# Prompt attention scores of a query block issued as one step, its two maps alternating per 512 keys on the two row halves of TensorE

## The chip, the cores and the metric

The kernel runs on one core of a Trainium2 chip. The metric is device time in microseconds (us), the median of three runs. Times taken from the trace are those of one profiled execution. The engines are TensorE (PE, with its weight loads shown apart as PEld), VectorE (DVE), ScalarE (ACT), GpSimd (POOL) and SyncE (SP, which issues the DMAs). Each has its own instruction stream, and they wait for each other on semaphores.

## What is computed

Two layers of a streaming encoder. Each normalises x (1024 prompt rows, 8 x 16 sample rows), projects it with one combined weight, runs two kinds of attention, gates, projects and adds. The change touches the attention of the prompt rows only:

```python
def diff_attn_block(q, k, v, q_pos, k_pos, lam):        # 4 heads, two maps m of 64 dims, v of 128 dims
    s = jnp.einsum('bqhmd,bkhmd->mbhqk', q, k).astype(jnp.float32) * (HEAD_DIM ** -0.5)
    mask = (k_pos[None, :] // CHUNK) <= (q_pos[:, None] // CHUNK)
    p = jax.nn.softmax(jnp.where(mask, s, NEG_INF), axis=-1)
    w = p[0] - lam * p[1]
    return jnp.einsum('bhqk,bkhe->bqhe', w.astype(v.dtype), v)

def sb_attn_block(q, k, v, q_pos, k_pos):               # 8 heads of 64 dims, strictly causal
    z = jnp.einsum('bqhd,bkhd->bhqk', q, k).astype(jnp.float32) * (HEAD_DIM ** -0.5)
    mask = k_pos[None, :] < q_pos[:, None]
    log_fail = jnp.where(mask, jax.nn.log_sigmoid(-z), 0.0)
    after = lax.cumsum(log_fail, axis=3, reverse=True) - log_fail
    a = jnp.where(mask, jnp.exp(jax.nn.log_sigmoid(z) + after), 0.0)
    return jnp.einsum('bhqk,bkhd->bqhd', a.astype(v.dtype), v)
```

Query block qb (128 rows) sees keys 0 to (qb + 1) x 128.

## The kernel before

Each layer runs three phases one after the other: the projection phase (tensors named A_, with the attention of the sample rows woven in), the prompt attention (B_), and the merge (D_); a final normalisation (E_) follows. Phases are separated by a barrier, so a microsecond on the path of the prompt attention is a microsecond of the kernel unless something inside that phase hides it. The prompt attention lies at about 930 to 1330 us (layer 0) and 2535 to 2940 us (layer 1).

In that phase one pass `h` handles one differential-attention head and two stick-breaking heads. It has 16 items n: items 0 to 7 are the eight query blocks of the differential head, whose "maps" m = 0, 1 are the head's two softmax maps; items 8 to 15 are the query blocks of the stick-breaking pair, whose "maps" are the two heads. There are four passes in each layer, eight in all, so 128 items, 64 of each kind. A map's queries and keys lie on 64 of the 128 partitions (map 0 on partitions 0 to 63, map 1 on 64 to 127), so its matmuls use one half of the rows of the PE array.

The scores of both maps live in one PSUM tensor `B_sc` of shape [128, 2, 1024], which is single-buffered: item n + 1 writes where item n was read. The order of the work is a list, `attention_steps`, from which each engine takes its own steps in that order. For a differential item n the steps are:

- scores (PE, L805): one matmul for each 512 keys or the rest of them, 1 for each map up to qb = 3 and 2 from qb = 4. Each shows as two records in the trace (float32). It waits until `s_free` says that this map of item n - 1 was read, and its last matmul raises `qk_done`.
- max (DVE): a small memset of the masked corner (L914) and a row reduction (L915) for each map, after `qk_done`.
- functions (ACT, L866): exp of each map, with its row sum (ACTIVATION_READ_ACCUMULATOR); it waits for that map's maximum and raises `s_free`.
- weights (DVE): reciprocal (L926), a small product (L927), and the combination of both maps (L929).
- the transposes of the weights (PE, L784), copied to SBUF alternately by ACT (L850) and DVE (L901); values (PE, L826); out (DVE, L950).

A stick-breaking item has no max; its functions are two sigmoids for each map (ACT L872, L873), then two maskings on POOL (L877), a scan (DVE L941) and a product (DVE L942) for each map. Its first sigmoid of a map overwrites `B_fun`, so it also waits for that map's product of item n - 1.

What ties the scores to the rest are these two lines:

```python
pe.wait_ge(S["s_free"], h * (2 * ITEMS) + (2 * n + m - 1))
...
dve.wait_ge(S["qk_done"], h * (2 * ITEMS) + (2 * n + m + 1))
```

For map 0 PE waits until map 0 of item n - 1 was read, for map 1 until map 1 of it was. On PE the scores of item n + 1 stand after the transposes of item n - 1 and before the values of item n - 1.

Of the kernel before, what the change touches and what calls it, by code (L numbers as in the profile page):

```python
# [15 lines left out]
P = 128  # L16
# [7 lines left out]
NP_T = SEQ // P  # L24
# [588 lines left out]
ITEMS = 2 * NP_T  # L613
# [3 lines left out]
def attention_steps():  # L617

    steps, r = [], 0

    def add(*step):
        steps.append(step)

    def rounds(kind, *what):
        nonlocal r
        add(kind, *what, r)
        r += 1  # L630

    def merged(*lists):


        total = max(len(x) for x in lists)
        for k in range(total):
            for x in lists:
                for call in x[k * len(x) // total:(k + 1) * len(x) // total]:
                    call[0](*call[1:])

    def slice_in(a):
        return [(rounds, "slice_t", a, which, half) for which in range(2) for half in range(2)]

    def scores(n, m):
        add("scores", n, m)
        if n < NP_T:
            add("max", n, m)

    def values(n):
        add("values", n)  # L650
        add("out", n)

    merged(slice_in(0))
    for m in range(2):
        scores(0, m)
        add("functions", 0, m)
    for n in range(ITEMS):
        if n == NP_T - 1:
            merged(slice_in(1))
        add("weights", n)  # L660
        if n + 1 < ITEMS:
            for m in range(2):
                scores(n + 1, m)
                add("functions", n + 1, m)
        if n:
            values(n - 1)
        merged([(rounds, "prob_t", n, u, j) for u in range(1 if n < NP_T else 2) for j in range((n % NP_T + 4) // 4)])
    values(ITEMS - 1)
    return steps, r


def phase_attention(nc, l, dram, const):
    scope, sbuf, psum = open_scope(nc, l)
    HD = HEAD_DIM
# [6 lines left out]
    with scope:  # L681
# [3 lines left out]
        S = {n: scope.enter_context(nc.semaphore(f"B{l}_{n}")) for n in names}  # L685
# [3 lines left out]
        qkt = [sbuf("B_qt", [P, SEQ]), sbuf("B_kt", [P, SEQ])]  # L689
# [7 lines left out]
        sc = psum("B_sc", [P, 2, SEQ])  # L697
# [16 lines left out]
        def turned(eng, h, r):  # L714

            eng.wait_ge(S["turned"], h * ROUNDS + (r + 1))

        def copied_one(eng, h, r):
            n = NTH[r] + 1 if r >= 0 else NTH[r] + 1 - COPIES[COPIER[r % ROUNDS]]
            eng.wait_ge(F[COPIER[r % ROUNDS]], h * COPIES[COPIER[r % ROUNDS]] + n)  # L720
# [10 lines left out]
        with nc.Block() as block:  # L731

            @block.sync
            def _(sp):
                def load_slice(h, dst, src, sem):
                    cols = slice(h * P - P, h * P)
                    sp.dma_start(dst[:, :, :], src[0:SEQ, cols].rearrange("(t p) c -> p t c", p=P)).then_inc(sem, 16)

                def load_queries_keys(h, a):
                    load_slice(h, nat[0], dram["q_da" if a == 0 else "q_sb"], S["nat_q"])  # L740
                    load_slice(h, nat[1], dram["k_da" if a == 0 else "k_sb"][l], S["nat_k"])

                def body(h, last):
                    for step in STEPS:
                        kind = step[0]
                        if kind == "scores" and step[1:] == (0, 0):

                            turned(sp, h, last_slice[0])
                            load_queries_keys(h, 1)
                            sp.wait_ge(S["pv_done"], h * ITEMS)  # L750
                            load_slice(h, nat_v[1], dram["v_sb"][l], v_nat_sems[1])
                        elif kind == "scores" and step[1:] == (NP_T, 0) and not last:
                            turned(sp, h, last_slice[1])
                            load_queries_keys(h + 1, 0)
                        elif kind == "out":
                            n = step[1]
                            dst = dram["o_da" if n < NP_T else "o_sb"]
                            qb = n % NP_T
                            cols = slice(h * P - P, h * P)
                            sp.wait_ge(S["o_ready"], h * ITEMS + (n + 1))  # L760
                            sp.dma_start(dst[qb * P:(qb + 1) * P, cols], o_st[:, n % 4, :]).then_inc(S[f"ost{n % 4}"], 16)
                            if n == NP_T - 1 and not last:

                                sp.wait_ge(S["pv_done"], h * ITEMS + NP_T)
                                load_slice(h + 1, nat_v[0], dram["v_da"][l], v_nat_sems[0])
                load_queries_keys(1, 0)
                load_slice(1, nat_v[0], dram["v_da"][l], v_nat_sems[0])
                for h in range(1, NC):
                    body(h, False)
                body(NC, True)  # L770
                for s in range(4):
                    sp.wait_ge(S[f"ost{s}"], 16 * (NC + 1) * ITEMS // 4)

            @block.tensor
            def _(pe):
                for h in range(1, NC + 1):

                    def bank_free(r):

                        copied_one(pe, h, r - 2)  # L780

                    def transpose_round(r, blocks):
                        for j, block_ in enumerate(blocks):
                            last = nc.tensor.transpose(tr[:, r % 2, j * P:(j + 1) * P], block_, ident[:, :])  # L784
                        last.then_inc(S["turned"], 1)

                    for step in STEPS:
                        kind, r = step[0], step[-1]
                        if kind == "slice_t":
                            _, a, which, half, r = step  # L790
                            bank_free(r)
                            if half == 0:
                                pe.wait_ge(S["nat_q" if which == 0 else "nat_k"], h * 32 + 16 * (a + 1))
                            transpose_round(r, [nat[which][:, half * 4 + j, :] for j in range(4)])
                        elif kind == "scores":
                            _, n, m = step
                            a, qb = n // NP_T, n % NP_T
                            keys = (qb + 1) * P
                            if (qb, m) == (0, 0):
                                copied(pe, h, last_slice[a])  # L800

                            pe.wait_ge(S["s_free"], h * (2 * ITEMS) + (2 * n + m - 1))
                            for c in range(0, keys, BLK):
                                e = min(keys, c + BLK)
                                last = nc.tensor.matmul(sc[:, m, c:e], qkt[0][m * HD:(m + 1) * HD, qb * P:(qb + 1) * P],  # L805
                                                 qkt[1][m * HD:(m + 1) * HD, c:e], start=True, stop=True)
                            last.then_inc(S["qk_done"], 1)
                        elif kind == "prob_t":
                            _, n, u, j, r = step
                            if j == 0:  # L810

                                pe.wait_ge(S["weights_ready"], h * (2 * ITEMS) + (2 * n + (2 if n < NP_T else u + 1)))
                            bank_free(r)
                            transpose_round(r, [ew[n % 2][:, u, t * P:(t + 1) * P] for t in range(4 * j, min(4 * j + 4, n % NP_T + 1))])
                        elif kind == "values":
                            n = step[1]
                            a, qb = n // NP_T, n % NP_T
                            copied(pe, h, last_prob[n])

                            pe.wait_ge(S["o_ready"], h * ITEMS + n)  # L820
                            if qb == 0:
                                pe.wait_ge(v_nat_sems[a], h * 16 + 16)
                            for u in range(a + 1):
                                cols = slice(0, P) if a == 0 else slice(u * HD, (u + 1) * HD)
                                for j in range(qb + 1):
                                    last = nc.tensor.matmul(ov[:, cols], wt[:, u, j * P:(j + 1) * P], nat_v[a][:, j, cols],  # L826
                                                            start=(j == 0), stop=(j == qb))
                            last.then_inc(S["pv_done"], 1)
# [571 lines left out]
```

## Time and profile before

| | |
|---|---|
| median of three runs | 3247.28 us (3239.22 to 3249.94) |
| the profiled execution | 3244.39 us, span 3242.6 us |
| mean granted TensorE clock (1 is full speed) | 0.912 |
| PE busy | 2774.6 us, 86% |
| DVE busy | 1599.5 us, 49% |
| ACT busy | 890.7 us, 27% |
| scores of the prompt (L805), PE busy | 257.9 us in 768 records |

The span is the time from the first to the last instruction; some 2 us lie around it. A busy share is an average over phases with different limits, so it doesn't say what bounds the prompt attention; the timeline of that phase does. In a timeline, equal neighbouring instructions of one engine are merged into one row, whose start and length are those of the whole group, and whose brackets give the idle time ahead of it and what ended that.

### The profile page before, as it was taken

To read this page: it belongs to the slowest core of one execution; us is meant where nothing else is said; L and a number is where in the kernel's file an instruction comes from. 1 tells how busy PE (TensorE), PEld (TensorE's weight loads), DVE (VectorE), ACT (ScalarE), POOL (GpSimd) and SP (SyncE) were. 2 spreads that over 40 slices of the span, in tenths; PEclk is the share of its full clock that TensorE was granted. 3 is DMA by queue.
4 is the path that set the end of the run, shared out by engine and by line. 5 is a ranking of instruction groups with operands and counts; after the bars stand their busy time and mean duration, and the time that the engine had idled before them with its cause. 6 is when DMAs were issued, how large, how long until landed. Compare 5 with 4: busy or idle time off the path is not lost. (4 is left out here: it accounts for less than half of the span.)

```text
span 3242.6 us, 50812 instructions
## 1 busy us (share of the span) xinstructions
PE 2774.6 (86%) x21040; PEld 2118.6 (65%) x21040; DVE 1599.5 (49%) x2127; ACT 890.7 (27%) x1535; POOL 114.0 (4%) x260
## 2 busy tenths in 40 slices
PE   3989999999978888689868999999999787886995
PEld 2867676767755556568657676776777555565784
DVE  3644345443236766664256244445241566765543
ACT  2122222222224444321031222222222334443101
POOL 0000000000001110100000000000000001110000
PEclk9989999999987988789989999999999878986998
DMA  6278787677421111253344687866673211113434
GB/s 221 94 243 282 258 293 260 206 246 250 140 64 49 31 51 29 85 176 126 108 161 163 226 281 256 303 221 233 207 248 109 74 28 48 32 32 127 156 129 169
DMA packets 315462, 519.94 MB, mean 160 GB/s; under 512 B 40224, under 2 KB 111008, under 8 KB 315168
## 3 DMA queue, kind: packets, MB, share of 16 engines
q1 hardware_dynamic: 315248, 516.89, 47.4%
q8 instruction: 158, 2.59, 0.3%
q14 instruction: 56, 0.46, 0.0%
HBM read 436.58 MB, written 84.93 MB: 161 GB/s over the span
## 5 line engine op out<-in xcount | busy, mean ns | idle before, releaser
L335 PE MATMUL A_acc<-A_w_hi,A_ht_hi 128*128 128x512 f32 x1728 | 719.7, 416 | 40.1 <-DVE A_w_lo L540 20.5
L335 PE MATMUL A_acc<-A_w_lo,A_ht_hi 128*128 128x512 f32 x1728 | 683.6, 396 | 0.0
L335 PE MATMUL A_acc<-A_w_hi,A_ht_lo 128*128 128x512 f32 x1728 | 683.2, 395 | 0.0
L335 PEld LDWEIGHTS A_acc<-A_w_hi,A_ht_hi 128*128 128x128 f32 x1728 | 330.3, 191 | 136.5 <-issue 27.8
L335 PEld LDWEIGHTS A_acc<-A_w_hi,A_ht_lo 128*128 128x128 f32 x1728 | 329.8, 191 | 74.0
L335 PEld LDWEIGHTS A_acc<-A_w_lo,A_ht_hi 128*128 128x128 f32 x1728 | 331.1, 192 | 57.7
L555 DVE STREAM_TRANSPOSE A_kt<-A_kt 128x2048 f32<-128x2048 f32 x128 | 293.2, 2302 | 85.5 <-DMA A_kt<-in_cache_da_k 73.1
L805 PE MATMUL B_sc<-B_kt,B_qt 64*128 64x512 f32 (+3 forms) x768 | 257.9, 637 | 49.1 <-ACT B_ew L866 31.7
L826 PEld LDWEIGHTS B_ov<-B_nat_v,B_wt 128*128 128x128 f32 x1728 | 241.2, 222 | 86.2 <-issue 61.0
L826 PE MATMUL B_ov<-B_nat_v,B_wt 128*128 128x64 f32 (+1 forms) x1728 | 264.2, 313 | 13.3 <-ACT B_wt L850 9.7
L440 ACT ACTIVATE A_stage<-A_acc 128x512 f32<-128x512 f32 x180 | 107.2, 596 | 416.0 <-PE A_acc L335 283.3
L784 PE MATMUL B_tr<-ident,B_ew 128*128 128x128 f32 x864 | 152.4, 314 | 76.9 <-ACT B_wt L850 61.7
L540 DVE TENSOR_TENSOR A_w_lo<-A_w_raw,A_w_hi 128x1024 fp32r<-128x1024 f32 x96 | 116.5, 1221 | 203.3 <-ACT A_w_hi L432 202.5
L805 PEld LDWEIGHTS B_sc<-B_kt,B_qt 64*128 64x128 f32 x768 | 121.2, 228 | 133.2 <-issue 67.8
L784 PEld LDWEIGHTS B_tr<-ident,B_ew 128*128 128x128 f32 x864 | 116.5, 165 | 98.1 <-issue 69.5
L482 ACT ACTIVATE A_pt<-A_tr 128x512 f32<-128x512 f32 x128 | 76.3, 596 | 363.5 <-PE A_tr L377 363.5
L941 DVE TENSOR_TENSOR_SCAN B_surv<-B_fun 128x255 f32<-128x255 f32 (+7 forms) x128 | 173.5, 1356 | 1.0 <-POOL B_ew L877 0.2
L432 ACT ACTIVATE A_w_hi<-A_w_raw 128x1024 fp32r<-128x1024 f32 x96 | 100.9, 1058 | 251.7 <-DMA A_w_raw<-in_w_in 136.2
L394 PE MATMUL A_ov<-A_v,A_pt 128*32 128x128 f32 x4096 | 140.4, 278 | 23.1 <-ACT A_pt L482 22.4
L394 PEld LDWEIGHTS A_ov<-A_v,A_pt 128*32 128x32 f32 x4096 | 105.4, 110 | 71.2 <-issue 45.1
L354 PE MATMUL A_csc<-A_kt,A_qkt 32*32 32x512 f32 x4096 | 143.7, 597 | 1.6 <-issue 1.5
L877 POOL TENSOR_SCALAR_AFFINE_SELECT B_fun<-B_fun 128x128 f32<-128x128 f32 x128 | 46.4, 362 | 2804.4 <-ACT B_fun L872 2803.8
(132 smaller groups left out, 3216.1 us busy)
## 6 DMA issues: line engine op xcount, KB each, us to landing
A_kt<-in_cache_da_k SPq DMA_DIRECT2D x64, 1024.0 KB, 11.1
A_v<-in_cache_da_v SPq DMA_DIRECT2D x64, 1024.0 KB, 6.3
A_kt<-in_cache_sb_k SPq DMA_DIRECT2D x64, 1024.0 KB, 11.4
A_v<-in_cache_sb_v SPq DMA_DIRECT2D x64, 1024.0 KB, 5.8
A_w_raw<-in_w_in SPq DMA_DIRECT2D x96, 512.0 KB, 4.7
tmp_gates<-A_stage SPq DMA_DIRECT2D x72, 256.0 KB, 4.6
D_gate<-tmp_gates SPq DMA_DIRECT2D x72, 256.0 KB, 3.6
D_w_raw<-in_w_merge SPq DMA_DIRECT2D x32, 512.0 KB, 5.7
```

What stands on the lines that cost most here:

```text
L335: last = nc.tensor.matmul(acc[:, n % 2, :], h[:, k, rows], w[:, slot, cols], start=(k == 0 and j == 0), stop=(k == KC - 1 and j == 2))
L354: last = nc.tensor.matmul(csc[32 * c:32 * c + 32, b, :], qkt[quad, 0, o:o + 32], kt[quad, :, o:o + 32], start=(d == 0), stop=(d == 3))
L394: last = nc.tensor.matmul(ov[32 * c:32 * c + 32, 0:P], pt[:, slot, j, 32 * c:32 * c + 32], v_in[:, slot, j, c * P:(c + 1) * P], start=Fals ...
L432: nc.scalar.activation(w_hi[:, n % WSLOTS, :], w_raw[:, n % 2, :], ACT.Copy).then_inc(S["w_hi_done"], 1)
L440: ins = nc.scalar.activation(stage[:, n % 2, :], acc[:, n % 2, :], ACT.Sigmoid if gate else ACT.Copy)
L482: nc.scalar.activation(pt[:, (r - 1) % 2, :, :], tr[:, :].rearrange("p (j c) -> p j c", j=PIECE), ACT.Copy)\
L540: nc.vector.tensor_tensor(w_lo[:, n % WSLOTS, :], w_raw[:, n % 2, :], w_hi[:, n % WSLOTS, :].bitcast(F32), ALU.subtract).then_inc(S["w_lo_ ...
L555: nc.vector.transpose(keys, keys).then_inc(S["key_turned"], 1)
L784: last = nc.tensor.transpose(tr[:, r % 2, j * P:(j + 1) * P], block_, ident[:, :])
L805: last = nc.tensor.matmul(sc[:, m, c:e], qkt[0][m * HD:(m + 1) * HD, qb * P:(qb + 1) * P], qkt[1][m * HD:(m + 1) * HD, c:e], start=True, s ...
L826: last = nc.tensor.matmul(ov[:, cols], wt[:, u, j * P:(j + 1) * P], nat_v[a][:, j, cols], start=(j == 0), stop=(j == qb))
L941: step_(nc.vector.tensor_tensor_scan(out_, in_, in_, 1.0, ALU.mult, ALU.bypass))
```

## The change

`scores(n, m)` becomes one step `scores(n)` for both maps. PE waits once, for the count that stood before map 1, and then issues the matmuls of both maps, alternating after each block of up to 512 keys. The last of them raises `qk_done` by 2, so both maps are announced together. The two max steps follow the scores step, and both functions steps follow these; no other engine's waits are changed.

```diff
-    def scores(n, m):
-        add("scores", n, m)
+    def scores(n):
+        add("scores", n)
         if n < NP_T:
-            add("max", n, m)
+            for m in range(2):
+                add("max", n, m)
...
         if n + 1 < ITEMS:
+            scores(n + 1)
             for m in range(2):
-                scores(n + 1, m)
                 add("functions", n + 1, m)
...
-            pe.wait_ge(S["s_free"], h * (2 * ITEMS) + (2 * n + m - 1))
+            pe.wait_ge(S["s_free"], h * (2 * ITEMS) + 2 * n)
             for c in range(0, keys, BLK):
                 e = min(keys, c + BLK)
-                last = nc.tensor.matmul(sc[:, m, c:e], qkt[0][m * HD:(m + 1) * HD, qb * P:(qb + 1) * P],
-                                 qkt[1][m * HD:(m + 1) * HD, c:e], start=True, stop=True)
-            last.then_inc(S["qk_done"], 1)
+                for m in range(2):
+                    last = nc.tensor.matmul(sc[:, m, c:e], qkt[0][m * HD:(m + 1) * HD, qb * P:(qb + 1) * P],
+                                     qkt[1][m * HD:(m + 1) * HD, c:e], start=True, stop=True)
+            last.then_inc(S["qk_done"], 2)
```

On PE, in the first pass of layer 0 around query block 5 of the differential head, the rows before were these (B_ew: weights being transposed into B_tr; B_ov: the product with the values; a matmul's shape is partitions x columns written):

```order
L784 MATMUL B_tr<-ident,B_ew 128x128 [waits B0_f_v,B0_weights_ready]
L784 MATMUL B_tr<-ident,B_ew 128x128 x3
L805 MATMUL B_sc<-B_kt,B_qt 128x512 [waits B0_s_free]
L805 MATMUL B_sc<-B_kt,B_qt 128x256
L805 MATMUL B_sc<-B_kt,B_qt 128x512 [waits B0_s_free]
L805 MATMUL B_sc<-B_kt,B_qt 128x256
L826 MATMUL B_ov<-B_nat_v,B_wt 128x128 [waits B0_o_ready,B0_f_v,B0_f_a]
L826 MATMUL B_ov<-B_nat_v,B_wt 128x128 x3
```

and in the changed kernel, at the same place:

```order
L785 MATMUL B_tr<-ident,B_ew 128x128 [waits B0_f_v,B0_weights_ready]
L785 MATMUL B_tr<-ident,B_ew 128x128 x3
L807 MATMUL B_sc<-B_kt,B_qt 128x512 [waits B0_s_free]
L807 MATMUL B_sc<-B_kt,B_qt 128x512
L807 MATMUL B_sc<-B_kt,B_qt 128x256 x2
L828 MATMUL B_ov<-B_nat_v,B_wt 128x128 [waits B0_o_ready,B0_f_v,B0_f_a]
L828 MATMUL B_ov<-B_nat_v,B_wt 128x128 x3
```

The second wait is gone, the first now asks for both maps, and the 512-key blocks of both maps stand ahead of both 256-key blocks. Transposes and values around them stay. In the same pass, query block 3 had one block for each map:

```order
L805 MATMUL B_sc<-B_kt,B_qt 128x512 [waits B0_s_free] x2
L826 MATMUL B_ov<-B_nat_v,B_wt 128x128 [waits B0_o_ready,B0_f_v,B0_f_a]
L826 MATMUL B_ov<-B_nat_v,B_wt 128x128
```

and has in the changed kernel:

```order
L807 MATMUL B_sc<-B_kt,B_qt 128x512 [waits B0_s_free]
L807 MATMUL B_sc<-B_kt,B_qt 128x512
L828 MATMUL B_ov<-B_nat_v,B_wt 128x128 [waits B0_o_ready,B0_f_v,B0_f_a]
L828 MATMUL B_ov<-B_nat_v,B_wt 128x128
```

Here the order of the matmuls is the same, and only the waits differ. DVE, ACT, POOL and SP have the same number of rows in the same order as before.

## Rows read from the trace of the kernel before

**Rows 1.** The source view of L805: what PE and PEld waited for (us, times)

```profile
  ACT B_ew L866: 77.9, 91
```

**Rows 2.** The waits of all engines: us in total, times, longest

```profile
ACT B_ew L866 <- DVE B_stats L915: 129.9, 55, 3.0
```

**Rows 3.** Timeline of a differential head, PE: scores of query blocks 0 to 7

```profile
1147.22 0.80 PE L805 MATMUL B_sc<-B_kt,B_qt 64*128 64x128 f32 x4 [0.90 <-issue]
1150.39 1.57 PE L805 MATMUL B_sc<-B_kt,B_qt 64*128 64x256 f32 x4 [2.37 <-ACT B_ew L866]
...
1152.97 2.16 PE L805 MATMUL B_sc<-B_kt,B_qt 64*128 64x384 f32 x4 [0.61 <-ACT B_ew L866]
...
1156.22 2.72 PE L805 MATMUL B_sc<-B_kt,B_qt 64*128 64x512 f32 x4
...
1160.66 2.75 PE L805 MATMUL B_sc<-B_kt,B_qt 64*128 64x512 f32 x8
...
1165.25 2.47 PE L805 MATMUL B_sc<-B_kt,B_qt 64*128 64x512 f32 x8
...
1169.80 2.82 PE L805 MATMUL B_sc<-B_kt,B_qt 64*128 64x512 f32 x8 [0.44 <-ACT B_ew L866]
...
1174.85 3.16 PE L805 MATMUL B_sc<-B_kt,B_qt 64*128 64x512 f32 x8 [0.28 <-ACT B_ew L866]
```

**Rows 4.** The same stretch, DVE: first memset of each query block, map 0

```profile
1148.07 0.11 DVE L914 MEMSET B_sc<- 64x64 f32 x1 [0.95 <-PE B_sc L805]
...
1151.69 0.11 DVE L914 MEMSET B_sc<- 64x64 f32 x1
...
1154.70 0.11 DVE L914 MEMSET B_sc<- 64x64 f32 x1 [0.23 <-PE B_sc L805]
...
1158.37 0.11 DVE L914 MEMSET B_sc<- 64x64 f32 x1 [0.38 <-PE B_sc L805]
...
1163.25 0.11 DVE L914 MEMSET B_sc<- 64x64 f32 x1 [1.07 <-PE B_sc L805]
...
1167.56 0.11 DVE L914 MEMSET B_sc<- 64x64 f32 x1
...
1172.37 0.11 DVE L914 MEMSET B_sc<- 64x64 f32 x1
...
1177.69 0.11 DVE L914 MEMSET B_sc<- 64x64 f32 x1
```

**Rows 5.** One turn on ACT, query block 5: both exps, the last row sum

```profile
1168.75 0.90 ACT L866 ACTIVATE B_ew<-B_sc,B_stats 128x768 f32<-128x768 f32 x1 [2.64 <-DVE B_stats L915]
...
1169.80 0.90 ACT L866 ACTIVATE B_ew<-B_sc,B_stats 128x768 f32<-128x768 f32 x1
1170.60 0.19 ACT L866 ACTIVATION_READ_ACCUMULATOR B_ew<-B_sc,B_stats 128x1 f32 x1
```

**Rows 6.** The same turn on DVE: weights of query blocks 4 and 5

```profile
1166.67 0.89 DVE L929 SCALAR_TENSOR_TENSOR B_ew<-B_ew,B_stats 128x640 f32<-128x640 f32 x1
...
1171.35 1.02 DVE L929 SCALAR_TENSOR_TENSOR B_ew<-B_ew,B_stats 128x768 f32<-128x768 f32 x1
```

**Rows 7.** Timeline of a stick-breaking pair, query block 5's scores and neighbours

```profile
1097.98 2.30 PE L805 MATMUL B_sc<-B_kt,B_qt 64*128 64x512 f32 x8
...
1100.40 0.83 DVE L942 TENSOR_TENSOR B_ew<-B_surv,B_ew 128x640 f32<-128x640 f32 x1
...
1101.31 0.81 ACT L872 ACTIVATE B_fun<-B_sc 128x768 f32<-128x768 f32 x1 [2.15 <-DVE B_ew L942]
```

**Rows 8.** The same pair, query block 7's scores, both maps free beforehand

```profile
1115.29 1.99 PE L805 MATMUL B_sc<-B_kt,B_qt 64*128 64x512 f32 x8
```

**Rows 9.** Windows: us, busy PE, PEld, DVE, ACT, POOL (x), PEclk, DMA, GB/s

```profile
1147.23:1164.29 17.06, 14.08 (x40) 8.66 (x41) 10.62 (x34) 6.67 (x19) 0.00 (x0) 0.50 0.38 101
1164.30:1181.00 16.70, 15.20 (x80) 9.74 (x78) 14.75 (x31) 8.65 (x17) 0.00 (x0) 1.00 0.04 12
```

**Rows 10.** Timeline of another differential head, PE: scores of query block 4

```profile
1055.14 1.60 PE L805 MATMUL B_sc<-B_kt,B_qt 64*128 64x512 f32 x8
```

More of the change, by code:

```diff
@@ L653, in attention_steps @@
     merged(slice_in(0))
+    scores(0)
     for m in range(2):
-        scores(0, m)
         add("functions", 0, m)
@@ L745, in body @@
                         kind = step[0]
-                        if kind == "scores" and step[1:] == (0, 0):
+                        if kind == "scores" and step[1] == 0:
                             turned(sp, h, last_slice[0])
@@ L751, in body @@
                             load_slice(h, nat_v[1], dram["v_sb"][l], v_nat_sems[1])
-                        elif kind == "scores" and step[1:] == (NP_T, 0) and not last:
+                        elif kind == "scores" and step[1] == NP_T and not last:
                             turned(sp, h, last_slice[1])
@@ L795, in _ @@
                         elif kind == "scores":
-                            _, n, m = step
+                            n = step[1]
                             a, qb = n // NP_T, n % NP_T
                             keys = (qb + 1) * P
-                            if (qb, m) == (0, 0):
+                            if qb == 0:
                                 copied(pe, h, last_slice[a])
-                            pe.wait_ge(S["s_free"], h * (2 * ITEMS) + (2 * n + m - 1))
+                            pe.wait_ge(S["s_free"], h * (2 * ITEMS) + 2 * n)
                             for c in range(0, keys, BLK):
                                 e = min(keys, c + BLK)
-                                last = nc.tensor.matmul(sc[:, m, c:e], qkt[0][m * HD:(m + 1) * HD, qb * P:(qb + 1) * P],
-                                                 qkt[1][m * HD:(m + 1) * HD, c:e], start=True, stop=True)
-                            last.then_inc(S["qk_done"], 1)
+                                for m in range(2):
+                                    last = nc.tensor.matmul(sc[:, m, c:e], qkt[0][m * HD:(m + 1) * HD, qb * P:(qb + 1) * P],
+                                                     qkt[1][m * HD:(m + 1) * HD, c:e], start=True, stop=True)
+                            last.then_inc(S["qk_done"], 2)
                         elif kind == "prob_t":
```

## The prediction

> **What bounds the kernel now.** The change touches only the prompt attention, so I read that phase alone: first what the scores wait for, then who waits for what, then the timeline of one differential head beside one stick-breaking pair.
>
> The scores wait mainly for ACT's exp of the item before: 77.9 us in 91 waits [rows 1]. B_sc is single-buffered, so PE can't write scores before exp has read the old ones. ACT in turn waits 129.9 us for DVE's row maxima [rows 2]. In a differential head the engines thus form a ring. One turn, from query block 4 to 5: DVE's weights end at 1166.67 + 0.89 = 1167.56 [rows 6], and at that very time the first memset of block 5 starts [rows 4]. Then come the reduction of map 0, exp of map 0 at 1168.75, exp of map 1 at 1169.80, its row sum ending at 1170.79 [rows 5], the weights of block 5, ending at 1172.37 [rows 6], and again a memset in the same instant [rows 4]. DVE and ACT alternate without a gap; PE's scores slip in beside them. Map 0's scores start after exp of map 0 (PE at 1169.80, released by ACT [rows 3]) while ACT still does exp of map 1, and are there when DVE has finished its weights. This early start is what keeps PE out of the ring.
>
> In the small blocks the cover is already gone: DVE waits for PE before the memset of map 0, by 0.23, 0.38 and 1.07 us at query blocks 2, 3 and 4 [rows 4]. So in this half of a head any later announcement of map 0 moves the whole ring.
>
> A stick-breaking item is different. At query block 5 the scores of both maps end at 1097.98 + 2.30 = 1100.28, but the sigmoid that reads them can't start before DVE's product, which ends at 1101.23; it starts at 1101.31 [rows 7]. Scores have 0.95 us to spare there.
>
> **The change, part by part.**
>
> *The wait.* PE now waits for both maps of item n - 1, the count that map 1 waited for before. Map 1's scores start when they did, relative to exp of map 1. Map 0's start moves back to the same moment. This costs nothing by itself on PE: what is queued behind (the values, then the transposes) stood behind map 1's scores before as well.
>
> *The announcement.* DVE's memset of map 0 was released at the end of map 0's matmuls, now at the end of the pair. The end of the pair stays where it was, if map 0 running beside map 1 doesn't slow it. That it doesn't is seen by comparing two rows. Query block 6's pair ends at 1172.62, and its map 1 was free only when exp of map 1 was done, at 1170.79 [rows 3, 5]: 896 columns of one map took at most 1.83 us. Where both maps were free beforehand, 2 x 1024 columns took 1.99 us [rows 8]; one map after the other, at 1.83 us for 896, they would take 4.2. So the two row halves already run in step, without the new order.
>
> The cost at a query block is then: end of the pair, plus the time from there to a released memset, less the start of the memset before. From rows 3 and 4, for blocks 1 to 7:
>
> - block 1: 1151.96 - 1151.69 = 0.27
> - block 2: 1155.13 - 1154.70 = 0.43
> - block 3: 1158.94 - 1158.37 = 0.57
> - block 4: 1163.41 - 1163.25 = 0.16
> - block 5: 1167.72 - 1167.56 = 0.16
> - block 6: 1172.62 - 1172.37 = 0.25
> - block 7: 1178.01 - 1177.69 = 0.32
>
> Sum 2.16 us. The release: at block 0, where both maps run in step, the memset starts at 1148.07, 0.05 us after the pair's end at 1148.02 [rows 3, 4]. It was released by map 0's end, which is a little earlier, so 0.05 is the lower bound; I take 0.07, and 0.10 as the upper. Seven times 0.07 is 0.49, so 2.65 us for a head. Block 0 adds a few hundredths, which I leave out.
>
> Nothing absorbs it. The delay enters before the memset and passes through the reduction, exp of map 0, exp of map 1, the weights and back; exp of map 1 also releases the next pair, so the next block loses its own amount again. Even at block 4, where PE came late to the scores (1.07 us of DVE's waiting), map 1 was held by exp of map 1, so that wait doesn't shrink. The heads repeat to within a few hundredths except where the clock differs. Eight heads: 8 x 2.65 = **21.2 us**; with the bounds of the release, 20 to 23.
>
> *The stick-breaking items.* The pair's end stays, and the sigmoid has 0.95 us to spare at block 5. Where scores and sigmoid nearly touch, both maps already ran together. I take 0; a reason for a gain I see none, and for a loss only the clock.
>
> *The order of the blocks.* It only matters from query block 4 on, and only if both maps are free and the chip would otherwise finish map 0 first. Eight records in 1.99 us [rows 8] and in 1.60 us [rows 10] say that it doesn't finish map 0 first, since by the rate above each of the two maps fills nearly all of that time. I take 0; bounds -2 us (a quarter of a microsecond at block 4 in eight heads, an estimate from the 1.60) and 0.
>
> The Trainium skill ("TensorE: Matmul & The Clock Gate", Part 3) says that matmuls on different row groups overlap, but also that they are a strict FIFO, "no reordering". By that rule the old order should have run map 0's second block ahead of map 1's first. Rows 8 speak against the strict form, and the measurement decides; its consequence is the third rival below.
>
> *The clock.* The granted clock is 0.50 from query block 0 through 4 of the head shown, then 1.00 [rows 9]: 1.2 and then 2.4 GHz. In three of the eight heads it is full already at block 4, where the pair takes 1.60 us [rows 10] against 2.75 [rows 3], 1.15 us less. The change spreads the same PE work over a longer turn (about 15% longer at blocks 1 to 3: 0.34, 0.50 and 0.64 us on turns of 2.58, 3.25 and 4.44, from start to start [rows 3]), so I expect a later rise rather than an earlier one: in the three heads block 4 falls to half clock, 3 x 1.15 = 3.5 us, and a little of block 5 in some, together **+4 us**. Bounds: 0, if the rise stays; and +18, if every head loses block 4 and also block 5 (a price for that is not in the trace; I use block 4's: 3.5 + 8 x 1.15 = 12.7, and 1.4 times that for the larger block).
>
> Sum: 21.2 + 0 + 0 + 4 = +25 us on the profiled execution's 3244.4, that is 3269.6. That execution lies 2.9 us under the median of its three runs, 3247.3; from the median the sum gives 3272.5. I say **3272**.
>
> **The rivals.**
>
> 1. *The clock falls back further* (chance 0.12). The ring with longer idle stretches on PE stays at 1.2 GHz through blocks 4 to 6. For it: at blocks 1 to 3 PE is busy most of the time and is still at half clock [rows 9]. Against it: from block 5 on PE had the full clock without a break. Price: 21 + 18 to 30 more, about 3290.
> 2. *Not slower: both maps in step bring the full clock earlier* (chance 0.05). If the paired start on an idle array raised the clock from query block 1 on, the ring would be shorter at blocks 1 to 4, where DVE waits for PE. The price from rows: the pairs less what map 1 trailed are 1.30, 1.73 and 2.15 us at blocks 1 to 3; half of them is 2.6 us a head, and block 4 gives 1.15 in the five heads at half clock: 21 + 6 = 27 us. Against 21 of loss that gives some 3242, no change to be measured. It decides from the full clock at block 1 in nearly all heads. Against it: the work in a turn is the same and the turn longer.
> 3. *The old order did keep the maps apart* (chance 0.03). Then alternating would shorten pairs at blocks 4 to 7 where both maps are free. In the ring this is block 4 only: at most 1 us a head, so 3272 - 8 = 3264. At blocks 5 to 7 map 1 is held by exp and now map 0 too, so nothing is won. This is what the strict order in the Trainium skill ("TensorE: Matmul & The Clock Gate", Part 3) would lead to.
> 4. *The change shows nothing, or a small gain* (0.03), because something I read as bound has slack: 3247 or a little under.
> 5. The forecast itself: 0.77, with 3262 to 3282 as its own range.
>
> **How the numbers follow.** The lower end, 3257, takes the bound of 20 us, no clock loss, and 10 us for the scatter of runs and passes (the three runs span 3239 to 3250); the upper, 3288, takes 23 + 18. Below lie rivals 2 and 4, above half of rival 1: some 0.15 in all. About 0.3%, 10 us, can be told from no change. Slower by more than that: the forecast, rivals 1 and 3, 0.92. Within: most of rivals 2 and 4, 0.06. Faster: 0.02.
>
> **What the changed profile would show.** Right: the memset of map 0 always bracketed by a wait for B_sc at blocks 2 to 7, about 0.2 to 0.6 us longer than before; the pairs of a differential head 1.6 to 2.1 us long at blocks 5 to 7 instead of 2.47 to 3.16, starting when exp of map 1 is done; ACT's wait for the maxima up by about 20 us; a head of eight items some 2.7 us longer; stick-breaking stretches unchanged. Wrong: pairs as long as before, or stick-breaking stretches that change by more than a microsecond, or full clock at block 1.

## The result and the profile after

The changed kernel takes 3270.07 us (median of four runs, 3265.56 to 3273.27) against 3248.61 (3239.22 to 3255.76) for the kernel before: the ratio is 1.0067, 95% interval 1.0038 to 1.0095. It is slower by 21.5 us. The profiled execution took 3265.56 us with a span of 3263.8, so 21.2 us more than the span before.

From the waits of the changed kernel, the row that answers to [rows 2] and the two on the scores (us in total, times, longest):

```profile
ACT B_ew L868 <- DVE B_stats L917: 156.7, 56, 3.3
...
PE B_sc L807 <- ACT B_ew L868: 85.1, 56, 2.8
...
DVE B_sc L916 <- PE B_sc L807: 40.8, 61, 1.3
```

ACT's wait for the maxima grew from 129.9 to 156.7 us, by 26.8. DVE waits for the scores 40.8 us in 61 waits, where the kernel before has 16.8 us in 29 (source view of L805). The timeline of the third differential head, the one of [rows 3] and [rows 4], shows where. PE, the pairs of query blocks 0 to 7:

```profile
1152.74 0.49 PE L807 MATMUL B_sc<-B_kt,B_qt 64*128 64x128 f32 x4 [0.90 <-issue]
1155.98 1.22 PE L807 MATMUL B_sc<-B_kt,B_qt 64*128 64x256 f32 x4 [2.75 <-ACT B_ew L868]
...
1159.10 1.65 PE L807 MATMUL B_sc<-B_kt,B_qt 64*128 64x384 f32 x4 [1.49 <-ACT B_ew L868]
...
1163.01 2.08 PE L807 MATMUL B_sc<-B_kt,B_qt 64*128 64x512 f32 x4 [1.11 <-ACT B_ew L868]
...
1167.73 2.50 PE L807 MATMUL B_sc<-B_kt,B_qt 64*128 64x512 f32 x8 [0.84 <-ACT B_ew L868]
...
1173.24 1.56 PE L807 MATMUL B_sc<-B_kt,B_qt 64*128 64x512 f32 x8 [0.58 <-ACT B_ew L868]
...
1178.19 1.77 PE L807 MATMUL B_sc<-B_kt,B_qt 64*128 64x512 f32 x8 [1.75 <-ACT B_ew L868]
...
1183.72 1.99 PE L807 MATMUL B_sc<-B_kt,B_qt 64*128 64x512 f32 x8 [1.79 <-ACT B_ew L868]
```

and DVE, the first memset of blocks 0, 2, 6 and 7, with the weights ahead of the last:

```profile
1153.31 0.11 DVE L916 MEMSET B_sc<- 64x64 f32 x1 [0.68 <-PE B_sc L807]
...
1160.84 0.11 DVE L916 MEMSET B_sc<- 64x64 f32 x1 [0.75 <-PE B_sc L807]
...
1180.05 0.11 DVE L916 MEMSET B_sc<- 64x64 f32 x1 [0.34 <-PE B_sc L807]
...
1184.22 1.15 DVE L931 SCALAR_TENSOR_TENSOR B_ew<-B_ew,B_stats 128x896 f32<-128x896 f32 x1
1185.80 0.11 DVE L916 MEMSET B_sc<- 64x64 f32 x1 [0.42 <-PE B_sc L807]
```

Read the last two rows against [rows 3, 4]. At block 7 the pair on PE is shorter, 1.99 us instead of 3.16, and PE looks better for it. But it starts when exp of map 1 is done, not exp of map 0, and ends at 1185.71. The weights are done at 1185.37. The memset that followed the weights at once before now starts at 1185.80, 0.42 us after them by its bracket. At block 2 the same wait was 0.23 and is 0.75. Each block hands its delay on: from the first memset of block 0 to that of block 7 this head took 29.62 us (1148.07 to 1177.69) and now takes 32.49.

Below, "differential stretch" is this interval, from the first memset of block 0 to the first memset of block 7 of one head, read from the two memsets' rows of the trace, and "stick-breaking stretch" is from the start of a pair's first scan to the end of its last.

### The profile page after: what moved, and what is told of

It is laid out like the page before. It is cut to its first block and busy times, and to the rows that moved or that the text cites. A ratio compares the mean times of both kernels' runs of the same rounds, so it can differ in the third digit from the quotient of the medians.

```text
span 3263.8 us, 50812 instructions
## 1 busy us (share of the span) xinstructions
PE 2728.9 (84%) x21040; PEld 2079.6 (64%) x21040; DVE 1597.9 (49%) x2127; ACT 890.2 (27%) x1535; POOL 113.8 (3%) x260
## 5 line engine op out<-in xcount | busy, mean ns | idle before, releaser
L807 PE MATMUL B_sc<-B_kt,B_qt 64*128 64x512 f32 (+3 forms) x768 | 208.5, 658 | 116.6 <-ACT B_ew L868 85.1
L828 PE MATMUL B_ov<-B_nat_v,B_wt 128*128 128x64 f32 (+1 forms) x1728 | 269.5, 317 | 14.1 <-ACT B_wt L852 10.6
L807 PEld LDWEIGHTS B_sc<-B_kt,B_qt 64*128 64x128 f32 x768 | 80.5, 234 | 194.0 <-ACT B_ew L868 101.7
```

## Experiments

### One part of the change at a time

**The joint wait alone.** Map 0's blocks again stand ahead of map 1's, and each map is announced by its own last matmul. Only the wait for both maps stays.

```diff
                             pe.wait_ge(S["s_free"], h * (2 * ITEMS) + 2 * n)
-                            for c in range(0, keys, BLK):
-                                e = min(keys, c + BLK)
-                                for m in range(2):
+                            for m in range(2):
+                                for c in range(0, keys, BLK):
+                                    e = min(keys, c + BLK)
                                     last = nc.tensor.matmul(...)
-                            last.then_inc(S["qk_done"], 2)
+                                last.then_inc(S["qk_done"], 1)
```

> The changed kernel with the joint wait kept, but map 0's matmuls ahead of map 1's and each map announced by its own last matmul. Late-start theory (both maps start when exp of map 1 is done, and run in step, so separate announcements come within some 0.05 us of each other): the cost stays nearly whole, 3244 + 22 = about 3266 to 3272, ratio to before 1.006 to 1.008, a differential stretch (first memset of query block 0 to that of query block 7) of about 32.4 us against 29.6. Announcement theory (it is the common announcement alone that costs): back to before, ratio 1.000, stretch 29.6 us.

Measured: 3274.52 us, ratio 1.0084 (1.0066 to 1.0103). The differential stretches are 32.36 or 32.37 us in seven heads and 31.21 in the one with full clock from block 4. Block 7's pair, with map 0's blocks listed first:

```profile
1186.08 1.99 PE L807 MATMUL B_sc<-B_kt,B_qt 64*128 64x512 f32 x8 [1.77 <-ACT B_ew L868]
```

Its length is that of the alternating order, 1.99 us. The joint wait costs the whole amount by itself. Both maps run in step whichever is listed first, so separate announcements win back only 0.12 us a head.

The median is 26 us above the kernel before, a little over the range expected. The profiled execution is the longest of the four (3287.46 us, the others 3271.86 to 3277.05), and its excess isn't in the differential heads, whose stretches sum to 257.8 us (258.7 in the changed kernel). In layer 1 its four stick-breaking stretches take 51.3 us at a granted clock of 0.78, where those of layer 0 take 48.9 to 49.5 at 0.86 to 0.87, and from a pair's last scan to the next head's first memset it takes 17.0 us instead of the 15.2 to 15.4 before. No run here separates why the clock was lower there.

**The common announcement alone.** The kernel before, with both its waits and its order.

```diff
-                            last.then_inc(S["qk_done"], 1)
+                            if m == 1:
+                                last.then_inc(S["qk_done"], 2)
```

> The kernel before, with its two waits and its order, but qk_done raised by 2 after map 1 only. Late-announcement theory: map 0 starts early as before, yet DVE hears of it only at the pair's end, so each block loses the same as in the changed kernel: about +20 to +24 us, ratio 1.006 to 1.008, stretch about 32.4 us, while the pairs on PE stay 2.5 to 3.2 us long at blocks 5 to 7. Late-start theory alone (the joint wait on PE is what costs): no change, ratio 1.000, stretch 29.6.

Measured: 3277.56 us, ratio 1.0088 (1.0066 to 1.0111). Block 7 of the third head:

```profile
1189.96 3.16 PE L805 MATMUL B_sc<-B_kt,B_qt 64*128 64x512 f32 x8 [0.60 <-ACT B_ew L867]
...
1191.64 1.15 DVE L930 SCALAR_TENSOR_TENSOR B_ew<-B_ew,B_stats 128x896 f32<-128x896 f32 x1
...
1193.20 0.11 DVE L915 MEMSET B_sc<- 64x64 f32 x1 [0.41 <-PE B_sc L805]
```

PE starts map 0 early and takes the 3.16 us it took before, and still DVE waits 0.41 us after its weights. The stretches are 31.40 to 32.10 us in six heads and 34.05 in two, where the clock stayed at half through block 5 and into block 6. The six are shorter than the 32.49 of the changed kernel because in them the clock rose during block 4's turn (4.0 to 4.7 us there, 5.15 in the changed kernel); every other turn agrees with the changed kernel's to 0.05 us. In two heads the stick-breaking stretch that follows is 51.3 us, again at a clock of 0.78. The median is 29 us above the kernel before, where 20 to 24 was expected. So each of the two edits costs it all, and undoing one of them would have brought nothing. Their costs don't add, because both move the same event, the moment at which DVE may touch map 0, to the same place.

**The order of the blocks alone.** The blocks alternate, with a wait for each map ahead of its first block and an announcement after its last.

```diff
                             for c in range(0, keys, BLK):
                                 e = min(keys, c + BLK)
                                 for m in range(2):
+                                    if c == 0:
+                                        pe.wait_ge(S["s_free"], h * (2 * ITEMS) + (2 * n + m - 1))
                                     last = nc.tensor.matmul(...)
-                            last.then_inc(S["qk_done"], 2)
+                                    if e == keys:
+                                        last.then_inc(S["qk_done"], 1)
```

> The 512-key blocks alternate between the maps, but each map has its own wait and its own announcement. Theory that the order of blocks neither wins nor costs: ratio 1.000 within 0.001, stretch 29.6 us (28.6 where the clock is full at block 4); map 0's second block now stands behind map 1's wait, but ends before DVE has finished its weights. Rival (map 0's second block held back reaches the ring at blocks 4 to 7): +2 to +8 us. Rival (alternating shortens the pairs that have both maps free): -2 to -8 us, seen in stick-breaking stretches shorter than 49 us.

Measured: 3246.5 us, ratio 0.9997 (0.9982 to 1.0011). Differential stretches are 28.55 to 29.63 us, stick-breaking ones 48.9 to 49.6. Block 7 again:

```profile
1172.40 3.16 PE L808 MATMUL B_sc<-B_kt,B_qt 64*128 64x512 f32 x8 [0.27 <-ACT B_ew L870]
...
1174.09 1.15 DVE L933 SCALAR_TENSOR_TENSOR B_ew<-B_ew,B_stats 128x896 f32<-128x896 f32 x1
1175.24 0.11 DVE L918 MEMSET B_sc<- 64x64 f32 x1
```

The memset follows the weights at once. The alternating order neither wins nor costs anything that can be measured: the interval reaches from 6 us less to 4 us more.

**The whole joint step, for the stick-breaking items only.** A branch on `a` keeps the old code for differential items (`a == 0`) and uses the changed code for the others.

> The joint step (one wait, alternating blocks, one announcement) for the stick-breaking items only; the differential items are as before. Slack theory: no change, ratio 1.000, stick-breaking stretches 49.0 to 49.5 us as before. Rival (the sigmoids wait for the later announcement): up to 0.3 us an item, +10 us or more.

Measured: 3247.01 us, ratio 1.0008 (0.9992 to 1.0024). Stick-breaking stretches are 49.3 to 49.7 us (before 48.9 to 49.5), differential ones 28.6 to 29.7. The slack of these items holds: the interval ends at 8 us more, under the 10 us or more that the rival gave, but it leaves room for a few.

### The ring

**Weights later on DVE.** If DVE and ACT form a ring, taking the weights out of it should shorten it. In the first kernel, the weights of item n go behind both maxima of item n + 1 (n = 0 to 6); in the second, between them.

```diff
-        add("weights", n)
+        late = n + 1 < NP_T
+        if not late:
+            add("weights", n)
         if n + 1 < ITEMS:
             for m in range(2):
                 scores(n + 1, m)
                 add("functions", n + 1, m)
+        if late:
+            add("weights", n)
```

> The kernel before, with DVE's weights of differential item n (n = 0 to 6) after both maxima of item n + 1 instead of ahead of them. If the ring of DVE and ACT bounds a differential head, the weights leave it: exp of map 0 of the next block no longer waits for them, and DVE's own work is left as the limit (at query block 5 about 4.3 us against a turn of 4.8). Estimate 0.3 to 0.5 us less a block, -10 to -25 us, ratio 0.992 to 0.997, stretch 26.5 to 28.5 us. Rival (the transposes and values behind the later weights are then late, or DVE now waits for PE ahead of the maxima): no change or up to +10 us.

> As the kernel before, with the weights of differential item n between the two maxima of item n + 1. Ring theory: exp of map 0 starts earlier by the weights' time, exp of map 1 waits for the second maximum as before, so the gain is smaller than with the weights behind both: -3 to -15 us, ratio 0.995 to 0.999. Rival: DVE waits for map 0's scores with the weights undone, +0 to +8 us.

Measured: 3356.2 us, ratio 1.0318 (1.0282 to 1.0355), and 3306.84 us, ratio 1.0172 (1.0143 to 1.0200). Both go the wrong way, by 110 and 61 us, far over the rivals' 10 and 8. The stretches of the first are 40.4 to 42.0 us, those of the second 32.0 to 34.6. The first one's timeline around block 6:

```profile
1092.22 0.19 ACT L870 ACTIVATION_READ_ACCUMULATOR B_ew<-B_sc,B_stats 128x1 f32 x1
...
1092.86 0.89 DVE L933 SCALAR_TENSOR_TENSOR B_ew<-B_ew,B_stats 128x640 f32<-128x640 f32 x1
...
1093.80 1.28 PE L788 MATMUL B_tr<-ident,B_ew 128*128 128x128 f32 x5 [2.38 <-DVE B_ew L933]
...
1095.01 2.90 PE L809 MATMUL B_sc<-B_kt,B_qt 64*128 64x512 f32 x8
```

Exp of map 0 of block 5 has its row sum at 1092.41, so block 6's scores of map 0 could begin there. But on PE the transposes of block 4's weights stand ahead of them. These wait for the weights, which end at 1093.75, and the scores begin at 1095.01, 2.6 us late. I had looked at the ring of DVE and ACT and named what is behind the weights (transposes, values), but missed that the next scores are behind the transposes in PE's stream. The clock has a share in the loss as well: from the first memset of block 5 to that of block 6 the granted clock is 0.76, where it was 1.00 before, and block 5's and block 6's pairs take 2.94 and 2.90 us (1.56 and 1.77 at full clock in the changed kernel). How much of the 110 us is the order and how much the clock is not separated. So these two runs don't say what the ring would be worth without the weights in it; for that the order on PE would have to change too.

### The clock

**Filling transposes in the kernel before.** Transposes of the identity into a spare PSUM bank, used by nothing, 10 ahead of the scores of query block 1 and 2 ahead of block 2's.

```diff
+                            if m == 0 and a == 0:
+                                for j in range((0, 10, 2, 0, 0, 0, 0, 0)[qb]):
+                                    nc.tensor.transpose(junk[:, j % 4 * P:(j % 4 + 1) * P], ident[:, :], ident[:, :])
                             pe.wait_ge(S["s_free"], h * (2 * ITEMS) + (2 * n + m - 1))
```

> The kernel before, with 10 idle-filling transposes of the identity into a spare PSUM bank ahead of query block 1's scores and 2 ahead of block 2's, in each differential head (their result is used by nothing). Clock theory (blocks 1 to 3 run at half clock because PE idled ahead of them): the full clock comes one to three blocks earlier, up to 26 us less, stretch 26 to 29 us. Rival (short transposes don't bring the clock up, or the pairs' start is late because of them): 0 to +4 us.

Measured: 3242.63 us, ratio 0.9984 (0.9971 to 0.9996). In the second head the clock is full at block 1 (the pair takes 1.04 us instead of 1.57), falls during block 2's pair (1.92 us, between 1.42 at full and 2.16 at half clock) and is half at block 3. The stretches are 28.3 to 29.5 us: some 0.4 us a head won. By the ratio that is 1 to 9 us, far from the 26 that was the upper end.

**Filling transposes in the changed kernel**, 12, 6, 5 and 2 ahead of blocks 1, 2, 3 and 4.

> The changed kernel with such filling transposes ahead of query blocks 1, 2, 3 and 4 (12, 6, 5 and 2), where PE waits for exp of map 1 anyway. Clock theory: full clock from block 2 or 3 on, 10 to 26 us under the changed kernel, that is 3244 to 3260 and about level with the kernel before; stretch 29 to 31.5 us against 32.5. Rival (no effect on the clock): 3265 to 3273.

Measured: 3249.95 us, ratio to the kernel before 1.0009 (0.9999 to 1.0019). The windows of the second head's differential stretch, and of the third head's in the changed kernel without fillers (us, busy PE, PEld, DVE, ACT, POOL, clock, DMA, GB/s):

```profile
1042.15:1071.34 29.19, 19.15 (x121) 12.15 (x121) 21.96 (x59) 13.53 (x33) 0.00 (x0) 1.00 0.24 66
```

```profile
1153.30:1185.80 32.50, 22.25 (x96) 12.76 (x97) 21.95 (x59) 13.53 (x33) 0.00 (x0) 0.74 0.22 58
```

DVE and ACT do the same work in both. PE does 25 records more and is busy 3.1 us less. The stretch is 29.19 us in seven of eight heads, 3.3 us shorter; in the eighth, where the clock fell for block 2, it is 29.92. In sum they take 234.3 us, as before the change (234.1). Nearly the whole loss is gone: by the two ratios to the kernel before, 1.0067 and 1.0009, some 19 us of the 21.5. One of the fillers' rows, with the pair of block 3 behind them:

```profile
1048.86 0.71 PE L806 MATMUL B_junk<-ident 128*128 128x128 f32 x5
...
1050.65 1.13 PE L811 MATMUL B_sc<-B_kt,B_qt 64*128 64x512 f32 x4 [1.08 <-ACT B_ew L872]
```

The pair takes 1.13 us where it took 2.08. The fillers end 1.08 us ahead of it and delay nothing.

**More filling transposes in the kernel before**, 10, 6, 3 and 1 ahead of blocks 1 to 4.

> The kernel before with filling transposes ahead of query blocks 1 to 4 of a differential head (10, 6, 3 and 1). Clock theory: full clock in all blocks, as in the changed kernel with fillers (stretch 29.2 us there); with map 0 starting early the stretch should be shorter than that by what the memsets still wait there for the pair, 1.3 us, so 27.9 us, and the kernel 1.7 us a head less than its own average of 29.2 before: 3234 to 3240, ratio 0.997. Rival (fillers in the shorter gaps delay the scores): stretch 29 us or more, ratio 1.000.

Measured: 3241.9 us, ratio 0.9991 (0.9977 to 1.0005). The differential stretches are as expected, 27.86 to 27.96 us, in six heads; in the other two, where the clock fell to half for the pairs of blocks 2 and 3, they are 29.10, and the span of the profiled execution is 3233.5. Against the changed kernel with fillers this is 29.19 - 27.86 = 1.33 us a head: the joint step costs that even at full clock, 10.6 us in eight heads. Of this the ratios to the kernel before (1.0009 and 0.9991) show some 6. But eight heads at 1.1 us less than before (234.1 us in sum before, 225.5 now) would be 8.6 us, and the median fell by 5.9, to just above the 3234 to 3240 expected, with an interval that reaches no change. Part is given back in other stretches: from block 7's first memset to the first scan it took 96.6 us over eight heads before and 113.2 in this profile, and between a pair's last scan and the next head's first memset 91.9 before and 80.8 now. Whether this version beats the kernel before stays unclear.

**Fillers ahead of the slice rounds too** (3 ahead of each of the 8 rounds that transpose queries and keys).

> The same with 3 filling transposes ahead of each of the 8 slice rounds of a pass (the transposes of queries and keys) as well. Clock theory: the stretches around the slices, 15.2 us from the last scan of a pass to the next head's first memset where the clock is half and 12.4 where it is full, go to 12.4 everywhere: another -10 to -20 us, ratio 0.991 to 0.995. Rival (PE is the limit in the slices, and each filler adds its own 0.1 to 0.2 us): up to +10 us.

Measured: 3263.33 us, ratio 1.0056 (1.0035 to 1.0077). From a pair's last scan to the next head's first memset it now takes 17.9 to 18.5 us in five of the six places. The timeline there:

```profile
1147.35 0.85 PE L793 MATMUL B_junk<-ident 128*128 128x128 f32 x3
1147.99 1.06 PE L785 MATMUL B_tr<-ident,B_nat_q 128*128 128x128 f32 x4
1148.85 0.85 PE L793 MATMUL B_junk<-ident 128*128 128x128 f32 x3
1149.48 1.06 PE L785 MATMUL B_tr<-ident,B_nat_q 128*128 128x128 f32 x4
```

PE has no gap here at half clock. Each group of three fillers pushes the real transposes back by some 0.64 us. The rival expectation was right in its direction: a filler is free only where PE waits. Its size was not, since against the version without these fillers the loss is some 21 us and not up to 10.

## Why the prediction was right

The forecast was 3272 us, and 3270.07 was measured. The mechanism is the one that was forecast. That the total came so close is in part luck, as the paragraph on the rest of the kernel shows.

*The wait and the announcement.* The forecast of 21.2 us rested on one moment, the first memset of each differential item, moving to the pair's end. That is what the trace shows at all blocks. The two experiments that keep one of the edits each take 1.0084 and 1.0088 times as long as the kernel before, and the two that leave this moment alone (the order, the stick-breaking items) cost nothing that can be measured. At equal clock the stretch grew from 29.63 to 32.49 us, 2.86, where 2.65 was summed. From one first memset to the next, the seven turns of the third head grew by 0.37, 0.53, 0.67, 0.27, 0.26, 0.34 and 0.43 us; with 0.07 for the release, 0.34, 0.50, 0.64, 0.23, 0.23, 0.32 and 0.39 were forecast. Of the signs named, only ACT's wait for the maxima is off: up by 26.8 us, where about 20 was forecast.

*The release.* It was the term that was mis-sized. From the pair's end to the memset 0.07 was taken out of 0.05 to 0.10. In the changed kernel, block 7's pair ends at 1185.71 and the memset starts at 1185.80, so it is 0.09; over blocks 1 to 7 of this head it is 0.09 to 0.10, 0.66 us in sum instead of 0.49. That is 0.17 of the missing 0.21 us, and the rest is hundredths in the other readings. The end of the pair itself stayed where the forecast put it: from the end of the last row sum of exp to the end of the next pair it takes 1.83 us at block 6 before and after, and at the other blocks the two differ by 0.02 at most.

*The maps in step.* The old order let both halves run together already, and a pair takes 1.99 us in either order (joint wait alone, and the changed kernel). The third rival is out: no run here shows map 1's blocks held behind map 0's second one. It was what the strict order in the Trainium skill ("TensorE: Matmul & The Clock Gate", Part 3) would lead to, and the traces do not agree with that order for matmuls on the two row halves.

*The clock.* Block 4 fell to half clock in the three heads that had it full, as forecast, while the last head, at half before, now has it full (31.33 us), which was not. Net that is 2 us, in place of the 4 taken. That the change makes the rise later is borne out by the other traces: in the two experiments that leave the differential heads as they were timed (the order alone, the stick-breaking items alone) the clock is full at block 4 in four and in five of eight heads, in the changed kernel and with the joint wait alone in one. The stretches sum to 234.07 us before and 258.72 after, +24.65 where the forecast for them was 25.

*The rest of the kernel.* The span grew by 21.2 only, because everything else took 3.5 us less in this execution. That this equals the 21.2 of the forecast's main term is chance. The forecast put the rest at nothing, and it is a sum of larger parts. From block 7's first memset to the first scan it took 96.6 us over eight heads before and 103.9 after: in three heads it is 14.4 to 14.6 us at a granted clock of 0.76 or 0.77, in the others 12.1 us at full clock, as in all heads before. Between a pair's last scan and the next head's first memset it took 91.9 us before and 85.3 after: 12.4 us where the clock is 0.88, 15.2 where it is 0.65. The stick-breaking stretches sum to 0.8 us less. These parts vary in the same way in runs that leave the differential heads as they were, so they are not shown to come from the change; no run here separates their cause. The profiled execution is also the fastest of the four of the changed kernel, the others being 4.5 to 7.7 us longer.

*Rival 2* (full clock from block 1) did not come by itself, but the fillers made it happen. Its price was set too high. At blocks 1 to 3 the fillers shorten the turns by 0.45, 0.74 and 0.94 us (3.99, 3.54 and 4.34 become 3.54, 2.80 and 3.40), 2.13 in sum where half of the pairs gave 2.6: no more can be won than DVE waited for the pairs, 0.46, 0.75 and 1.05 us, and then the weights come last. Block 4 gives 1.16, as taken. On the rival's own count that is 8 x 2.13 + 5 x 1.16 = 22.8 us, an estimate from these rows, in place of 27. Its conclusion (no change left to measure) holds for the kernel with fillers all the same, 1.0009.

*Rivals 1 and 4.* The clock did not stay down through blocks 4 to 6 in the changed kernel's trace. With the common announcement alone it did in two heads (34.05 us), so the mechanism of rival 1 exists, at 1.6 us a head above the changed kernel's 32.49. No slack had hidden the loss in the differential heads.

## What to carry to other kernels

When two halves of a buffer are produced and consumed alternately, look at which half is released early and what its early start covers. Merging two waits into one makes the producer's own row shorter (257.9 us of busy PE became 208.5 here) while the consumer waits longer; merging two announcements into one leaves the producer's row as it was (3.16 us at block 7) and makes the consumer wait as long. The consumer's first instruction after the hand-over is the one to read. Before an instruction is moved back on one engine, follow it through the in-order stream of the engine that waits for it: the costliest miss here was a matmul behind a transpose behind the moved weights.

## What the hardware showed unexpectedly

Filling transposes in PE's idle time held the granted clock at 1.00 through blocks 1 to 4 of a differential head (in seven of eight heads of the changed kernel, in six of the kernel before), where it was half otherwise at blocks 1 to 3 and in most heads at block 4. They made block 3's pair 1.13 instead of 2.08 us long. That won back some 19 us of 3270 in the changed kernel, although they do no useful work; where PE had no idle time they cost about 0.2 us each.

Matmuls on the two row halves started in step although four records of one map stood in the program ahead of the first of the other: eight records of 512 columns in 1.99 us with either order. With the joint wait alone, where map 0's four records come first, two records start together at 1186.1, before a third one starts. In the kernel before, while map 0 alone was free (block 7, from 1174.85), one record starts at a time, at 1174.9, 1175.4 and 1175.8.
